# X by transposes, masks on GpSimd, and one matmul over both activation parts in the query tiles

### Which function is being tuned?

```python
mod = jnp.dot(jax.nn.silu(c), w_ada) + b_ada
shift1, scale1, gate1, shift2, scale2, gate2 = jnp.split(mod[:, None, :], 6, axis=-1)
h = rms_norm(x, norm1_w) * (1.0 + scale1) + shift1
proj = jnp.dot(h, w_in)            # conv q/k/v, z, beta, decay, attention q/k/v, gates
...
a_kk = jnp.where(strict, jnp.einsum('bhncd,bhnsd->bhncs', k_beta, k) * decay, 0.0)
t_inv = lax.linalg.triangular_solve(eye + a_kk, jnp.broadcast_to(eye, a_kk.shape),
                                    left_side=True, lower=True, unit_diagonal=True)
u = jnp.einsum('bhncs,bhnse->bhnce', t_inv, v_beta)
```

### What was edited?

Three things. In the q tiles of the DeltaNet projection, the high and low parts of the activations now lie in one tile, and one matmul streams both past the high weights (264 columns); the two halves of the result are evacuated by ScalarE and added by GpSimd. In the levels, X is no longer updated by a matmul and a subtraction; T is, and X is its transpose, copied from PSUM by ScalarE (the last level still updates X alone). The mask of a level is no longer put on Y by VectorE: GpSimd puts it on `amat` ahead of the level (`a_lvl`), and ScalarE copies Y. Third, 12 `ada` slots move from the projection tiles into the pairs: five per pair instead of two, one in each of the levels 1 to 5.

```diff
@@ -79,10 +79,12 @@
 ROWS_PAIR = 2 * KT
 assert sum(n for _, n in ROWS_AT) + ROWS_FRONT == ROWS_PAIR
 
+HIGHS_AT = {"first": 6, "front": 6, **{f"lvl{lvl}": 6 + lvl for lvl in range(1, LEVELS)}, "s0v": 14, "s1r": 16, "s2r": 17, "ends": 18, "oks": 19, "own": 20}
 LOWS_AT = {"first": 4, "front": 5, **{f"lvl{lvl}": 5 + lvl for lvl in range(1, LEVELS)}, "s0v": 13, "s1r": 14, "s1v": 15, "s2r": 16, "s2v": 17, "ends": 18, "own": 19}
 
-ADA_PAIR = 2
-ADA_AFTER = tuple(W_GATE + ROWS_PAIR // 4 * p + n for p in range(HEADS // 2) for n in (2, 3))
+ADA_PAIR = 5
+ADA_PAIRS = N_ADA - ADA_PAIR * HEADS // 2
+ADA_AFTER = {W_GATE + ROWS_PAIR // 4 * p + n: many for p in range(HEADS // 2) for n, many in ((2, 1), (3, 2), (4, 2))}
 
 
 def stream_plan():
...
@@ -94,12 +96,10 @@
         many = 0
         if w in (W_SWQ - 1, W_GATE + 1):
             many = 3
-        elif w in (W_DN, W_DN + 1):
-            many = 1
         elif W_DN <= w < W_Z:
-            many = 2 if w % 3 != (W_DN + 2) % 3 or w < W_DN + 12 else 1
+            many = 2 if (w - W_DN) % 3 == 0 and W_DN < w < W_DN + 19 else 1
         elif w in ADA_AFTER:
-            many = 1
+            many = ADA_AFTER[w]
         for _ in range(many):
             plan.append(("ada", ada))
             ada += 1
...
@@ -158,8 +158,8 @@
 
 
     r = region(phase, SBUF_END)
-    act_hi = r("act_hi", [P, KT, TOKENS], FP32R)
-    act_lo = r("act_lo", [P, KT, TOKENS], FP32R)
+    act_parts = r("act_parts", [P, 2, KT, TOKENS], FP32R)
+    act_hi, act_lo = act_parts[:, 0, :, :], act_parts[:, 1, :, :]
     after_act = r.where[0]
     y_hi = r("y_hi", [P, 2 * HEADS, P], FP32R)
     y_lo = r("y_lo", [P, 2 * HEADS, P], FP32R)
...
@@ -343,6 +351,14 @@
             if 0 <= j < 2:
                 return mostream[2 * n + j]
 
+    def at_level(p, lvl, b):
+
+        return 3 * (LEVELS - 1) * p + 3 * (lvl - 1) + b + 1
+
+    def at_update(p, lvl, b):
+
+        return 3 * (LEVELS - 2) * p + 3 * (lvl - 1) + b + 1
+
     def batch_units(b):
 
         return [(0, 0), (0, 1), (1, 0), (1, 1)] if b == 0 else [(b - 1, 2 + i) for i in range(3)]
...
@@ -415,6 +422,10 @@
             pool.wait_ge(dn_evac, t + 1)
             places = 1 if t % 3 == 2 else BLOCKS
             x = xpad[t % 2]
+            if places == 1:
+                halves = q_halves(t)
+                pool.tensor_tensor(x[:, 0, :], halves[:, 0:PLACE], halves[:, PLACE:], ALU.add).then_inc(q_added, 1)
+                pool.wait_ge(q_added, t // 3 + 1)
             pool.tensor_tensor(x[:, 0:places, 0:HALO], x[:, 0:places, 0:HALO], hm[:, 0:places, 0, :], ALU.mult)
             pool.tensor_tensor(x[:, 0:places, PLACE - HALO:], x[:, 0:places, PLACE - HALO:], hm[:, 0:places, 1, :], ALU.mult).then_inc(halo_cut, 1)
             if t >= 1:
...
@@ -440,15 +451,23 @@
                 pool.dma_start(q_in[:, j, :], dn_d[3 * h + 2][:, 0:P]).then_inc(head_in, 16)
 
         load_pair(0)
-        pool.dma_start(dm_raw[:, :, :], unit_masks.rearrange("p (m n) -> p m n", n=P)).then_inc(dm_in, 16)
+        pool.dma_start(dm_raw[:, :, :, :], unit_masks.rearrange("p (u m n) -> p u m n", m=M_KINDS, n=P)).then_inc(dm_in, 16)
         pool.dma_start(dk_raw[:, :, :], own_keep.rearrange("p (m n) -> p m n", n=P)).then_inc(dm_in, 16)
         store_conv(3 * HEADS - 1)
         pool.wait_ge(conv_stored[1], 16 * 3 * HEADS // 2)
-        for p in range(1, PAIRS):
-
-            pool.wait_ge(n_made, 3 * p)
-            pool.wait_ge(v_turned, 2 * p)
-            load_pair(p)
+        for p in range(PAIRS):
+
+            if p < PAIRS - 1:
+                pool.wait_ge(n_made, 3 * (p + 1))
+                pool.wait_ge(v_turned, 2 * (p + 1))
+                load_pair(p + 1)
+            for lvl in range(1, LEVELS):
+                for b in range(3):
+                    if lvl == 1:
+                        pool.wait_ge(a_made, 3 * p + b + 1)
+                    if p or lvl > 1:
+                        pool.wait_ge(y_mm, at_level(p, lvl - 1, b))
+                    pool.tensor_tensor(a_lvl[b][:, :, :], amat[b][:, :, :], joins[:, lvl, :].unsqueeze(1).to_broadcast([P, batch_n[b], P]), ALU.mult).then_inc(a_masked, 1)
 
 
         pool.wait_ge(o_lo, PAIRS)
...
@@ -563,7 +582,7 @@
             x = xpad[t % 2][:, :, :].rearrange("p s n -> p (s n)")
             b = 2 * (t % 2)
             if t % 3 == 2:
-                act.activation(x[:, 0:PLACE], bank[b][:, 0:PLACE], ACT.Copy).then_inc(dn_evac, 1)
+                act.activation(q_halves(t), bank[b][:, 0:2 * PLACE], ACT.Copy).then_inc(dn_evac, 1)
             else:
                 act.activation(x[:, 0:PAIR_TOKENS], bank[b][:, 0:PAIR_TOKENS], ACT.Copy)
                 act.activation(x[:, PAIR_TOKENS:], bank[b + 1][:, 0:PAIR_TOKENS], ACT.Copy).then_inc(dn_evac, 1)
...
@@ -702,30 +721,51 @@
             if p == 0:
 
                 act.wait_ge(conv_stored[1], 16 * 3 * HEADS // 2)
-            for b in range(3):
-                act.wait_ge(x_turned, 3 * p + b + 1)
+            def copy_x(lvl, b):
+
+                act.wait_ge(x_turned, at_level(p, lvl + 1, b))
                 act.activation(Xm[b][:, :, :], bank[X_BANK[b]][:, 0:batch_n[b] * P].rearrange("p (c n) -> p c n", n=P), ACT.Copy).then_inc(x_copied, 1)
-            gates_to(rows_by(p, "front"))
+
+            def copy_y(lvl, b):
+
+                act.wait_ge(y_mm, at_level(p, lvl, b))
+                act.activation(Ym[b][:, :, :], bank[Y_BANK[b]][:, 0:batch_n[b] * P].rearrange("p (c n) -> p c n", n=P), ACT.Copy).then_inc(ym_copied, 1)
+
+            copy_x(0, 0)
+            copy_x(0, 1)
+            gates_to(p, HIGHS_AT["front"])
             for lvl in range(1, LEVELS):
-                gates_to(rows_by(p, f"lvl{lvl}"))
+                copy_y(lvl, 0)
+                copy_y(lvl, 1)
+                if lvl == 1:
+                    copy_x(0, 2)
+                gates_to(p, HIGHS_AT[f"lvl{lvl}"])
+                copy_y(lvl, 2)
+                if lvl < LEVELS - 1:
+                    copy_x(lvl, 0)
+                    copy_x(lvl, 1)
+                if lvl == 4:
+                    gate_values(2 * p)
+                if lvl < LEVELS - 1:
+                    copy_x(lvl, 2)
 
             for s in range(3):
                 for j in range(2):
                     act.wait_ge(vn_mm[j], 3 * p + s + 1)
                     act.activation(vdec[:, j, :], bank[1 + j][:, P:2 * P], ACT.Copy, scale=kd_u[:, 2 + s, 2 * p + j:2 * p + j + 1]).then_inc(v_copied[j], 1)
                 if s:
-                    gates_to(rows_by(p, f"s{s}r"))
+                    gates_to(p, HIGHS_AT[f"s{s}r"])
                 if p < PAIRS - 1:
                     if s == 0:
                         squares(p + 1)
                     else:
                         inverse_roots(p + 1, s - 1)
                 if s == 0:
-                    gates_to(rows_by(p, "s0v"))
+                    gates_to(p, HIGHS_AT["s0v"])
             if p < PAIRS - 1:
                 inverse_roots(p + 1, 2)
-            gates_to(rows_by(p, "ends"))
-            gates_to(rows_by(p, "oks"))
+            gates_to(p, HIGHS_AT["ends"])
+            gates_to(p, HIGHS_AT["oks"])
             act.wait_ge(ovn_mm, p + 1)
             for j in range(2):
                 act.activation(vnew[:, 2 * j:2 * j + 2, :], bank[1 + j][:, 2 * P:4 * P].rearrange("p (c n) -> p c n", n=P), ACT.Copy).then_inc(ov_copied, 1)
...
@@ -1044,32 +1082,31 @@
         normalize(0)
         stream_to(W_GATE + 1)
         dve.wait_ge(dm_in, 32)
-        dve.tensor_copy(dm[:, :, :, :].rearrange("p u m n -> p (u m) n"), dm_raw[:, :, :]).then_inc(dm_cast, 1)
+        dve.tensor_copy(keep[:, :, :], dm_raw[:, :, M_KEEP, :]).then_inc(dm_cast, 1)
+        dve.tensor_tensor(joins[:, :, :], dm_raw[:, 0, M_LVL:, :], dm_raw[:, 1, M_LVL:, :], ALU.add).then_inc(dm_cast, 1)
         dve.tensor_copy(dk[:, :, :], dk_raw[:, :, :]).then_inc(dm_cast, 1)
 
         dve.wait_ge(z_evac, 2)
         zv = z_tok[:, :].rearrange("p (h n) -> p h n", n=P)
         dve.tensor_tensor(zv, zv, par[:, ONW:ONW + P].unsqueeze(1).to_broadcast([P, HEADS, P]), ALU.mult).then_inc(onwz, 1)
-        stream_to_ada(5 * KT)
-
-
-        def update(p, lvl, b):
+        stream_to_ada(ADA_PAIRS)
+
+
+        def update_t(p, lvl, b):
 
             n = batch_n[b]
-            bx, bt = bank[X_BANK[b]], bank[Y_BANK[b]]
-            dve.wait_ge(xp_mm[b], 6 * p + lvl)
+            dve.wait_ge(tp_mm, at_update(p, lvl, b))
             if lvl == 1:
-                dve.wait_ge(x_copied, 3 * p + b + 1)
+                dve.wait_ge(t_made, 3 * p + b + 1)
             else:
-                dve.wait_ge(x_upd[b], 6 * p + lvl - 1)
-            dve.tensor_tensor(Xm[b][:, :, :], Xm[b][:, :, :], bx[:, 0:n * P].rearrange("p (u n) -> p u n", n=P), ALU.subtract).then_inc(x_upd[b], 1)
-            if lvl < LEVELS - 1:
-                dve.wait_ge(tp_mm[b], 5 * p + lvl)
-                if lvl == 1:
-                    dve.wait_ge(t_made, 3 * p + b + 1)
-                else:
```

(143 more changed lines are left out.)

41 lines of the change are left out of this document (15 added, 26 removed).

### What does the profiler show before the change?

One profiled execution on the slowest core, in us unless ns is written; L12 is line 12 of the kernel. 1 busy time (PEld: TensorE's weight loads), 2 busy tenths in 40 slices (PEclk: granted clock), 3 DMA queues, 4 the chain that ended last, 5 costly groups with the idle time before them and its releaser, 6 DMA issues.

```text
span 1335.6 us, 16766 instructions; the slowest of 8 cores (1320.4 to 1335.6 us)
## 1 busy us (share of the span) xinstructions
PE 1133.4 (85%) x6686; PEld 970.2 (73%) x6686; DVE 1028.8 (77%) x1270; ACT 643.1 (48%) x905; POOL 77.8 (6%) x120
## 2 busy tenths in 40 slices
PE   0522999999999977988988989989986999999995
PEld 0322789999999956977877878868775777777774
DVE  3578658899987958677777877868877888888883
ACT  0401755544443456125144134147666776767662
POOL 0000000132211111000000000000000000000000
PEclk9955999998998997999999999999998999999997
DMA  9999486999999799144143242159995999999992
GB/s 292 338 316 339 150 278 214 278 301 311 303 302 289 251 295 304 33 158 162 70 154 128 95 175 76 66 190 313 333 314 190 314 345 336 337 337 338 338 339 84
DMA packets 47325, 326.83 MB, mean 245 GB/s; under 512 B 5632, under 2 KB 5632, under 8 KB 9744
## 3 DMA queue, kind: packets, MB, share of 16 engines
q1 hardware_dynamic: 42192, 306.59, 68.8%
q0 software_dynamic: 5056, 19.17, 4.7%
HBM read 320.50 MB, written 5.24 MB: 244 GB/s over the span
## 4 chain that ended last, share of the span: by engine, by line
PE 37%; DVE 26%; DMA 24%; ACT 8%; issue 4%; SPq 0%; POOL 0%; DVEq 0%; ACTq 0%; POOLq 0%
DMA raw<-in_wstream_dram 14%; DVE w_lo L860 11%; PE bank L1291 8%; PE bank L1292 8%; PE bank L1293 8%; DVE ada_acc L838 6%; DMA raw<-in_adastream_dram 5%; ACT w_hi L476 5%; DMA raw<-in_mostream_dram 5%; PE bank L1572 3%; PE bank L1576 2%; PE bank L1322 2%; PE bank L1566 1%; DVE conv L994 1%; DVE ada_acc L852 1%
## 5 line engine op out<-in xcount | busy, mean ns | idle before, releaser
L476 ACT ACTIVATE w_hi<-raw 128x1024 fp32r<-128x1024 f32 x408 | 412.8, 1053 | 371.0 <-DMA raw<-in_wstream_dram 262.5
L860 DVE TENSOR_TENSOR w_lo<-raw,w_hi 128x1024 fp32r<-128x1024 f32 x408 | 485.5, 1228 | 120.5 <-ACT w_hi L476 119.0
L1291 PE MATMUL bank<-w_hi,h_hi 128*128 128x512 f32 x416 | 180.4, 434 | 32.4 <-DVE w_lo L860 23.2
L838 DVE SCALAR_TENSOR_TENSOR ada_acc<-raw,csilu,ada_acc 128x2048 f32<-128x2048 f32 x75 | 176.1, 2348 | 31.7 <-DMA raw<-in_adastream_dram 29.5
L1291 PE MATMUL bank<-act_hi,w_hi 128*128 128x264 f32 (+1 forms) x640 | 186.5, 291 | 1.8 <-DVE w_lo L860 1.8
L1293 PE MATMUL bank<-act_lo,w_hi 128*128 128x264 f32 (+1 forms) x640 | 182.8, 286 | 0.0
L1292 PE MATMUL bank<-act_hi,w_lo 128*128 128x264 f32 (+1 forms) x640 | 182.6, 285 | 0.0
L1292 PE MATMUL bank<-w_hi,h_lo 128*128 128x512 f32 x416 | 169.1, 407 | 0.0
L1293 PE MATMUL bank<-w_lo,h_hi 128*128 128x512 f32 x416 | 168.9, 406 | 0.0
L1291 PEld LDWEIGHTS bank<-w_hi,h_hi 128*128 128x128 f32 x416 | 81.3, 195 | 67.2 <-DVE w_lo L860 31.5
L1291 PEld LDWEIGHTS bank<-act_hi,w_hi 128*128 128x128 f32 x640 | 123.9, 194 | 3.0 <-issue 1.9
(11 more groups left out here) (292 smaller groups left out, 1722.1 us busy)
## 6 DMA issues: line engine op xcount, KB each, us to landing
raw<-in_wstream_dram SPq DMA_DIRECT2D x172, 1024.0 KB, 8.5
raw<-in_adastream_dram SPq DMA_DIRECT2D x80, 1024.0 KB, 9.4
raw<-in_mostream_dram SPq DMA_DIRECT2D x32, 1024.0 KB, 8.7
raw<-in_adalast_dram SPq DMA_DIRECT2D x8, 1024.0 KB, 4.9
xs<-in_xT_dram POOLq DMA_DIRECT2D x1, 4224.0 KB, 44.7
dn_d<-conv POOLq DMA_DIRECT2D x16, 256.0 KB, 7.4
dm_raw<-in_unit_masks_dram POOLq DMA_DIRECT2D x1, 2560.0 KB, 17.2
k_in<-dn_d POOLq DMA_DIRECT2D x8, 256.0 KB, 4.8
```

Of the source, the lines that this page charges most:

```text
L476: act.activation(w_hi[q % 4][:, :], raw[pos % 4][:, half * PIECE:(half + 1) * PIECE], ACT.Copy).then_inc(hi_done, 1)
L838: dve.scalar_tensor_tensor(out=acc[:, :], in0=src[:, :], scalar=csilu[:, m:m + 1], in1=acc[:, :], op0=ALU.mult, op1=ALU.add).then_inc(ada_ ...
L860: dve.tensor_tensor(w_lo[q % 4][:, :], raw[POS_W[w] % 4][:, half * PIECE:(half + 1) * PIECE], w_hi[q % 4][:, :].bitcast(FP32), ALU.subtrac ...
L1291: pe.matmul(out, a_hi, b_hi, start=first, stop=False)
```

### How fast was the old version?

| what | value |
|---|---|
| time, median of 3 runs | 1337.22 us (1336.84 to 1338.07) |
| span of the profiled execution (slowest core) | 1335.6 us |
| busy: TensorE, VectorE, ScalarE, GpSimd | 85%, 77%, 48%, 6% |
| from the start to the norm and the conditioning's first two sections | 0 to 126 us: DMA share 0.97 |
| attention projections | 126 to 217 us |
| DeltaNet projection tiles | 217 to 476 us |
| z and the masks' load | 476 to 536 us: DMA share 0.92 |
| four pairs of heads | 536 to 909 us, some 93 us each: DMA share 0.31 to 0.39 |
| merge, output projection, MLP | 909 to 1336 us: DMA share 0.88 to 0.97 |

### What did the forecast say?

The prediction took TensorE as the limit in the projection tiles and levels. From 1337 us it took 15 (query tiles), 2 (conditioning), 36 (levels) and 1 (mask table), added 6 (late weights, ScalarE's copies): 1289 us, range 1276 to 1318.

### What happened to the run time?

The edit saved 1.0% of the run time.

The changed kernel took 1326.74 us (median of 4 runs, 1316.24 to 1328.74) where the kernel before took 1337.1 us (1336.84 to 1338.07). The ratio is 0.9898 with a 95% interval of 0.9856 to 0.9939; it leaves out a run in which the cores of one die were slowed. The forecast was 1289 us, with a range of 1276 to 1318; the result lies outside it.

What follows compares the result with a forecast made beforehand.

Steps and rivals of the forecast that it cites:

- likeliest case: Whole kernel: 1289 us, with a chance of 0.89 for faster by over 0.2%.
- the strongest way to a slower time: Levels: three GpSimd masks of 2.5 us, waiting while VectorE works, make a level 9.8 us, the kernel 1340; slower: chance 0.08.
- some 7.2 forecast: Levels of the inverse: the new loop goes by TensorE at about 7.2 us, 1.8 us less per level.
- the pairs' forecast of 30 us: Four pairs: five levels each save 1.8 us, 36 us in all, less 6 us for late weights and ScalarE's copies.
- late weights and ScalarE's queue: Pairs: denser weight slots come late and ScalarE's copies queue behind its splits, taking 6 us off the gain.
- 15 us for the query tiles: Projection tiles: 16 of 48 matmuls fall away in each of 8 query tiles, at 0.12 us each.
- 2 for the conditioning steps: Projection tiles: 12 moved steps take 28 us off VectorE, which was not the limit, so a gain of 2 us.

### Why was the prediction wrong?

It forecast a gain of 48 us, to 1289 us; the slowest core gained 10, a core whose clock held gained 23.

**The main cause: GpSimd's masks hold up VectorE.** The forecast let GpSimd's masks run beside the rest at no cost in its likeliest case; this is the step that failed. It kept them as the strongest way to a slower time, but priced them there as a level that grows long because three masks of 2.5 us do not fit in it. A mask took 1.45 to 1.70 us in the mean, and they fit: a level took 7.12 us, for 8.98 before and some 7.2 forecast. What they cost is elsewhere. VectorE's operations with two inputs in SBUF stand still while a mask runs: the subtraction from the identity took 1.38 us in the mean for 0.60, a conditioning half 1.69 us for 1.28, and one weight split (`raw` less `w_hi`) in every pair 2.28 us for 1.22. With the masks cut to 8 columns the four pairs took 340.9 us, for 357.8 in the changed kernel and 370.2 before. The masks took 17 us back, 13 of them in the first levels and in the fronts of the pairs, where the subtractions and splits are on the path. In the levels 2 to 5 they cost 2.4 us, though the conditioning halves are held there.

So the pairs' forecast of 30 us (36 for the levels less 6 for late weights and ScalarE's queue) is within 1 us of what they give without the masks, but that is luck in part. It gave each of five levels 1.8 us. With the small masks the levels 2 to 5 gave 28 us over the four pairs, near the 29 of the forecast, but the first levels gave 2 instead of 7, and that shortfall and the 6 us taken off nearly cancel.

**The tiles: TensorE was busy, but sparing it did not end them earlier.** The forecast read 185.8 busy us of 188 as the limit and took 15 us for the query tiles and 2 for the conditioning steps. TensorE's time on the query tiles did fall, from 44 to 34 us. But the wide query tiles alone, put into the kernel before, left the end of the tiles where it was (481.3 us for 478.9), and with the conditioning slots put back into the changed kernel it was again 480.8 us. With the slots moved and the tiles narrow, the end was 472.3 us; with both, 468.1 us. So the slots, priced at 2 us because VectorE was not the limit, gave 6.6 by themselves, and the query tiles gave 4 beside them and nothing without them. What TensorE was spared came back as its waiting for VectorE: with the wide tiles alone it waited 8.5 us for the attention's probabilities (1.9 before) and 8.0 us for low weight parts (4.0 before). Whether the moved slots help by VectorE's time (164 busy us of 188 before) or by the transfers (DMA share 0.91 before) is not separated. And GpSimd's addition of 1.5 us was left out of the sum: ScalarE waited 24 us for GpSimd's halo cuts, which come after it, on core 2 of the changed kernel, for 0.6 before. The tiles gave 11 us of 17.

**Late weight slots and ScalarE's queue: a smaller term than forecast.** The forecast took 6 us off for them. With the conditioning slots back, which makes the weights less late and frees the conditioning halves from the masks as well, the pairs took 4.4 us less; so late weights are worth at most that.

The masks (17 us) and the tiles (6 us) leave 48 - 17 - 6 = 25 us for a core whose clock held, and 23 were measured.

**The clock: not in the forecast.** In the profiled execution the granted clock of two cores stood at 0.81 from 289 to 450 us, but for a few us at 0.5, and their tiles ended 11 to 12 us later than the others'. The time is that of the slowest core, so a gain of 23 us showed as 10; in the one of the first four runs in which all cores kept a mean of 0.938 or more, the kernel took 1316.24 us, 21 less than before. The forecast had read its rows at a clock of 0.96 and took that for given. That the wide matmuls cause the fall was my theory, and it fell: with the narrow tiles put back it was there, and in the unchanged kernel half of the cores over 17 runs had it as well. Why none of the first four runs of the kernel before was longer than 1338 us while three of the changed kernel's had fallen cores stays open; chance and the chip's condition at the time are not told apart.

The slower time of 1340 us, which the forecast had for masks that do not fit, did not come either.

### What carries over to other kernels?

An idle engine is not a free engine: before work moves to GpSimd, list VectorE's operations with two SBUF inputs that will run at the same time, find those that another engine waits for, and put the masks beside those that read PSUM. Here the held conditioning halves stood still for 15.5 us and the time grew by 2.4; the held subtractions and splits stood still for 13 us and the time grew by about as much. A stage in which TensorE is 99% busy can still give nothing back when it is spared 12 us, even with VectorE at 87%: ask which waits of other engines the change makes longer, here those behind one addition on GpSimd. And on eight cores judge a change by the cores whose clock did not fall, since one fallen pair of cores hides half of 23 us.

### What did the runs show of the hardware that was not expected?

- The granted clock has a value of 0.81 beside 0.5 and 1, and holds it for over 100 us. In the changed kernel's profile cores 6 and 7 had it while 4 and 5 stayed at 0.98; in a later profile of the unchanged kernel cores 0 to 3 fell together at 318 to 319 us. The Trainium skill, page "TensorE: Matmul & The Clock Gate", Part 1, states a peak-current limiter that takes a whole die to 13/16 when three of its cores run dense matmuls; the value agrees (13/16 = 0.81), and so does the second profile, but in the first one the whole die does not fall, and there the measurement decides.
- A fall cost more in the unchanged kernel: where both kernels were run again on one chip, its cores with a mean clock under 0.93 ended at 1356 us in the median for 1333, those of the changed kernel at 1323 for 1306, while the mean clock of such cores was 0.913 in both. Why is not shown.
- In these traces the 32 matmuls of one column that sum a conditioning section among the tiles are followed by a stretch at a granted clock of 0.5, 7 us long in the changed kernel. A query tile right behind it took 6.1 to 6.8 us for 3.94, and a narrow one 10.07 for 5.49.
- A GpSimd product of 128x512 took 1.70 us and one of 128x384 took 1.45 us in the mean, some 2.5 times VectorE's 0.69 and 0.56 us; a product of 128x8 still took 0.59 us. All three are means beside a working VectorE, and may hold waiting for it.
